# Sliding-window attention with scores and bias in 64x64 tiles of TensorE, over the 192 keys of a half query block

**Profiler page.** One profiled execution on the slowest core, in us unless ns is written; L12 is line 12 of the kernel. 1 busy time (PEld: TensorE's weight loads), 2 busy tenths in 40 slices (PEclk: granted clock), 3 DMA queues, 4 the chain that ended last, 5 costly groups with the idle time before them and its releaser, 6 DMA issues.

```text
span 1250.5 us, 22099 instructions; the slowest of 8 cores (1244.7 to 1250.5 us)
## 1 busy us (share of the span) xinstructions
PE 1210.7 (97%) x7738; PEld 663.3 (53%) x7738; DVE 669.3 (54%) x1382; ACT 397.4 (32%) x720; POOL 127.0 (10%) x210
## 2 busy tenths in 40 slices
PE   5999999999999999999999999999999899999997
PEld 1444444445565566655546544444455566656666
DVE  3457756473287449843371487579634633322226
ACT  3435311551223522233452224442243433001123
POOL 1112120120000000010120000000100000001100
PEclk9999999999999999999999999999999999999999
DMA  8769655496363244452394553346454155555523
GB/s 194 163 124 221 148 114 96 70 112 100 63 128 72 45 84 92 83 90 38 63 118 79 101 114 68 71 90 112 75 80 79 18 121 123 117 104 109 101 36 144
DMA packets 74827, 123.81 MB, mean 99 GB/s; under 512 B 27800, under 2 KB 42552, under 8 KB 74304
## 3 DMA queue, kind: packets, MB, share of 16 engines
q0 software_dynamic: 43632, 80.79, 42.2%
q1 hardware_dynamic: 31088, 41.61, 10.9%
HBM read 186.60 MB, written 18.58 MB: 164 GB/s over the span
## 4 chain that ended last, share of the span: by engine, by line
PE 87%; DVE 4%; DMA 3%; ACT 3%; issue 2%; DVEq 0%; SPq 0%; ACTq 0%; POOLq 0%
PE ps L1141 47%; PE ps L1153 23%; PE ps L1165 2%; PE psy L1354 2%; PE ps L1354 2%; PE psy L1165 2%; DVE hA_s L1587 1%; PE psy L1218 1%; PE ps L1190 1%; DMA xT_s<-xT 1%; DMA wf<-wgu 1%; PE psy L1123 1%; DMA wf<-wd 1%; DVE hB_s L1587 1%; PE ps L1199 1%
## 5 line engine op out<-in xcount | busy, mean ns | idle before, releaser
L1141 PE MATMUL ps<-hB_s,wf 128*128 128x384 bf16 (+1 forms) x2112 | 330.8, 317 | 4.8 <-DMA wf<-wgu 2.5
L1141 PE MATMUL ps<-hA_s,wf 128*128 128x512 bf16 x1376 | 304.8, 381 | 4.1 <-DVE hA_s L1587 2.9
L1153 PE MATMUL ps<-aT_s,wf 128*128 128x512 bf16 (+4 forms) x1628 | 303.6, 342 | 2.3 <-DMA wf<-wd 2.2
L1141 PEld LDWEIGHTS ps<-hB_s,wf 128*128 128x128 bf16 x2112 | 205.9, 98 | 125.4 <-issue 9.3
L1596 DVE TENSOR_TENSOR aT_s<-ps,sg_s 128x512 bf16<-128x512 f32 (+2 forms) x220 | 130.5, 595 | 263.0 <-PE ps L1141 223.9
L1409 ACT ACTIVATE sg_s<-ps 128x512 f32<-128x512 f32 (+2 forms) x220 | 114.1, 522 | 443.2 <-PE ps L1141 432.6
L1153 PEld LDWEIGHTS ps<-aT_s,wf 128*128 128x128 bf16 x1628 | 154.9, 98 | 136.2 <-issue 11.7
L1141 PEld LDWEIGHTS ps<-hA_s,wf 128*128 128x128 bf16 x1376 | 134.2, 98 | 164.7 <-issue 9.9
L1604 DVE SCALAR_TENSOR_TENSOR xT_s<-ps,xT_s 128x512 f32<-128x512 f32 (+4 forms) x168 | 95.9, 573 | 146.5 <-PE ps L1153 146.2
L2061 POOL DMA_DIRECT2D wf<-wgu x87 | 46.6, 536 | 646.2 <-PE ps L1141 492.3
L1393 ACT ACTIVATE hB_s<-xT_s 128x384 bf16<-128x384 f32 (+3 forms) x104 | 47.5, 476 | 75.5 <-DVE xT_s L1604 46.4
(11 more groups left out here) (246 smaller groups left out, 998.2 us busy)
## 6 DMA issues: line engine op xcount, KB each, us to landing
wf<-wgu POOLq DMA_DIRECT2D x87, 512.0 KB, 6.3
wf<-wd POOLq DMA_DIRECT2D x59, 352.0 KB, 4.7
scr_tab<-hB_s SPq DMA_DIRECT2D x8, 512.0 KB, 4.9
hA_s<-scr_tab SPq DMA_DIRECT2D x16, 256.0 KB, 3.4
hB_s<-scr_tab SPq DMA_DIRECT2D x16, 256.0 KB, 3.6
yT<-xT_s SPq DMA_DIRECT2D x8, 512.0 KB, 3.1
xT_s<-xT SPq DMA_DIRECT2D x4, 768.0 KB, 6.7
yT<-xT_s SPq DMA_DIRECT2D x8, 384.0 KB, 2.4
```

The costliest lines, as they stand in the source:

```text
L1141: mm = e.matmul(ps[b][:, :n], w4[:, u, kc, :], m.hs(kc, ti), start=kc == 0, stop=kc == KC - 1)
L1153: mm = e.matmul(ps[b][:, :n], w3[:, jj, :], m.as_(jj, ti)[:, o:o + n], start=jj == 0, stop=jj == NJH - 1)
```

**Starting point.**

| what | value |
|---|---|
| median of 3 runs | 1253.09 us (1251.17 to 1427.4) |
| the profiled execution | 1252.05 us |
| its span, slowest core | 1250.5 us (1244.7 to 1250.5 over the cores) |
| PE busy | 1210.7 us, 97% |
| DVE busy | 669.3 us, 54% |
| ACT busy | 397.4 us, 32% |
| chain that ended last, PE's share | 87% |

**Reference program.**

```python
    kb, vb = band(k), band(v)     # blocks n-1 and n for query block n
    logits = jnp.einsum('bnqgrd,bnkgd->bngrqk', qb, kb).astype(jnp.float32) * (HEAD_DIM ** -0.5)
    d = qi - kj + BLOCK
    valid = (d >= 0) & (d < WINDOW) & ((blk > 0) | (kj >= BLOCK))
    logits = logits + rel_bias_for(d, rel_bias)
    logits = jnp.where(valid[:, None, None], logits, NEG_INF)
    p = sink_probs(logits, sinks)
    out = jnp.einsum('bngrqk,bnkgd->bnqgrd', p.astype(vb.dtype), vb)
```

**Modification.** A slot now handles either s = 0 or s = 1. With s = 0 it scores 128 keys for each of the two half blocks: columns 0 to 255 hold the first half's older block, columns 256 to 511 hold, on the lower 64 partitions, keys 0 to 63 of block n for the first half and, on the upper 64, keys 64 to 127 of block n-1 for the second half. With s = 1 it scores block n for the second half. Bias and scores are issued as matmuls of 64 rows by 64 columns, one for each group g (rows) and each 64 keys c (columns). Values, sink, reciprocal and product are done once per block for both halves: values as 8 matmuls over 128 keys and 8 over 64. The bias table keeps four 64-key tiles per group, loaded by six smaller transfers instead of one.

```diff
@@ attention @@
+        def pv(n):
+            self.add('pv', n, self.bank[6] + self.bank[7])
+            pt[0] = pt[1] = [(S.pv, n)]
...
+            for s in range(2):
+                if s == 0 and prev is not None:
+                    pv(prev)
+                scores(n, s)
+                if s == 0 and prev is not None:
+                    finish(prev)
...
@@ tensor: score @@
-                for g in range(2):
-                    en.after(had[g])
-                    for c in (slice(0, 64), slice(64, 128)):
-                        e.matmul(ps[2 + g][c, 0:nk], m.ident[:, c], m.BT[:, 0:nk // 256, 4 * g:4 * g + 4, 64 * h:64 * h + 64],
-                                 start=True, stop=False, skip_group_check=True)
+                corners = [(c, g) for c in range(2 if n or s else 1) for g in range(2)]
+                for c, g in corners:
+                    gs = slice(64 * g, 64 * g + 64)
+                    if s == 0:
+                        b0, nb = (2 * c, 2) if n else (1, 1)
+                    else:
+                        b0, nb = 2 - c, 1
+                    o = 256 if s == 0 and n == 0 else 0
+                    e.matmul(ps[2 + g][64 * c:64 * c + 64, o:o + 256 * nb], m.ident[gs, 64 - 64 * g:128 - 64 * g], m.bias[gs, b0:b0 + nb],
+                             start=True, stop=False, skip_group_check=True)
...
-                    for g in range(2):
-                        gs = slice(64 * g, 64 * g + 64)
-                        mm = e.matmul(ps[2 + g][:, c0:c0 + 256], m.kT[gs, kb * 128:(kb + 1) * 128], m.q[gs, :, q0:q0 + 64],
-                                      start=False, stop=True, skip_group_check=True)
+                def scored(c, g, key, h, o):
+                    gs = slice(64 * g, 64 * g + 64)
+                    return e.matmul(ps[2 + g][64 * c:64 * c + 64, o:o + 256], m.kT[gs, key:key + 64], m.q[gs, :, q0 + 64 * h:q0 + 64 * h + 64],
+                                    start=False, stop=True, skip_group_check=True)
+                if s == 0:
+                    if n:
+                        for c, g in corners:
+                            scored(c, g, 128 * (n - 1) + 64 * c, 0, 0)
+                    for c, g in corners:
+                        mm = scored(c, g, 128 * (n - 1) + 64 if c else 128 * n, c, 256)
...
+                else:
+                    for c, g in corners:
+                        mm = scored(c, g, 128 * n + 64 * c, 1, 0)
...
@@ tensor: pv @@
+                for h in range(2) if n else (1,):
+                    for den in range(2):
                         for g in range(2):
                             gs = slice(64 * g, 64 * g + 64)
-                            mm = e.matmul(ps[6 + h][gs, 256 * den:256 * den + 256], m.ones1[:, :] if den else m.vtok[:, kb, gs],
-                                          m.pT[2 * h + g][:, c0:c0 + 256], start=den == 0 and kb == kbs[0], stop=kb == n, skip_group_check=True)
+                            mm = e.matmul(ps[6 + h][gs, 256 * den:256 * den + 256], m.ones1[:, :] if den else m.vtok[:, n - 1 + h, gs],
+                                          m.pT[2 * h + g][:, 0:256], start=den == 0, stop=n == 0, skip_group_check=True)
+                for den in range(2):
+                    for h in range(2) if n else (0,):
+                        hs = slice(64 * h, 64 * h + 64)
+                        for g in range(2):
+                            gs = slice(64 * g, 64 * g + 64)
+                            mm = e.matmul(ps[6 + h][gs, 256 * den:256 * den + 256], m.ones1[hs, :] if den else m.vtok[hs, n - h, gs],
+                                          m.pT[g][hs, 256:512], start=n == 0 and den == 0, stop=True, skip_group_check=True)
...
@@ scalar: score and att @@
-                    e.activation(out=m.pT[2 * h + g][:, 0:nk], in_=ps[2 + g][:, 0:nk], func=AF.Exp).then_inc(*S.pexp((n, h, g)))
+                ks, c0, c1 = slice(0, 128 if n or s else 64), 0 if n or s else 256, 256 if s else 512
+                    e.activation(out=m.pT[2 * s + g][ks, c0:c1], in_=ps[2 + g][ks, c0:c1], func=AF.Exp).then_inc(*S.pexp((n, s, g)))
...
-                rt = m.rt[h][:, 0:256]
+                e.activation(out=m.rt[0], in_=m.rt[0], func=AF.Ln).then_inc(*S.lnd(n))
...
@@ vector: att @@
+                e.tensor_tensor(out=rt, in0=m.att[:, :, 1], in1=m.ES[:].unsqueeze(1).unsqueeze(3).to_broadcast([128, 2, 4, 64]), op=add).then_inc(*S.den(n))
+                en.wait_ge(S.rden, n)
+                e.tensor_tensor(out=m.q[:, :, q0:q0 + 128].rearrange("p r (h q) -> p h r q", h=2), in0=m.att[:, :, 0], in1=rt, op=mul).then_inc(*S.attn(n))
...
```

More of the change, by code:

```diff
@@ L241, in alloc @@
         self.bgl = sb("bgl_s", [128, 4], F32)
-        self.BT = sb("BT_s", [128, 2, 8, 128], BF16)
+        self.BT = sb("BT_s", [128, 2048], BF16)
         self.ident = sb("ident_s", [128, 128], BF16)
@@ L256, in alloc @@
         y = self.es.enter_context(nc.psum_tensor("psy", [128, 1024], F32))
+        self.att = y[:, :].rearrange("p (h d r q) -> p h d r q", h=2, d=2, r=4)
         self.ps.append(y[:, 0:512])
@@ L297, in alloc @@
         self.uxs = self.a3[:, 0:4, 1024:1088].rearrange("p k (l b) -> p k l b", l=4)
-        self.cKT = self.BT[:].rearrange("p a h q -> p (a h) q")
+        self.bias = self.BT[:, 0:1024].rearrange("p (b r q) -> p b r q", b=4, r=4)
+        self.cKT = self.BT[:].rearrange("p (b q) -> p b q", q=128)
         self.cV = self.BzR[:].rearrange("p a b r g q -> p (a b r g q)")[:, 0:2048].rearrange("p (b n) -> p b n", n=128)
@@ L307, in alloc @@
         R = self.R = self.mix[:, :].bitcast(F32)
-        self.stage = R[:, 0:2048].rearrange("p (b q) -> p b q", b=16)
+        self.stage = R[:, 0:768].rearrange("p (o r q) -> p o r q", o=3, r=4)
         self.fmask = R[0:8, 2048:2560].rearrange("p (a q) -> p a q", a=2)
@@ L811, in attention, with scores, finish @@
         pt = [list(self.sg[0]), list(self.sg[1])]
[L813 to L824, removed]
+        def scores(n, s):
+            self.add('score', half, n, s, [self.bank[2], self.bank[3]], pt[s])
+            self.bank[2] = [(S.pexp, (n, s, 0))]
+            self.bank[3] = [(S.pexp, (n, s, 1))]
+        def pv(n):
+            self.add('pv', n, self.bank[6] + self.bank[7])
+            pt[0] = pt[1] = [(S.pv, n)]
+        def finish(n):
+            self.add('att', half, n, self.rt[0])
+            self.bank[6] = self.bank[7] = self.rt[0] = [(S.attn, n)]
         prev = None
         for n in range(8 * half, 8 * half + 8):
[L828 to L834, removed]
+            for s in range(2):
[4 more added lines that the diff above has]
+                    finish(prev)
+                if (n, s) == (8 * half + 7, 1):
+                    self.sg = [[(S.pv, n)], [(S.pv, n)]]
                 yield None
-        pv(*prev)
-        finish(*prev)
-        self.sg = [list(pt[0]), list(pt[1])]
+            prev = n
+        pv(prev)
+        finish(prev)
         yield 0.0
@@ L1180, in tensor @@
             elif kind == 'score':
-                half, n, h, had, _ = a
-                q0 = n * 128 + 64 * h - HBASE[half]
+                half, n, s, had, _ = a
+                q0 = n * 128 - HBASE[half]
                 ti = BLK_TILE[n]
-                nk = 512 if n else 256
                 en.wait_ge(S.dma('id'), 0)
                 en.wait_ge(S.setd, 'tables')
-                for g in range(2):
-                    en.after(had[g])
-                    for c in (slice(0, 64), slice(64, 128)):
-                        e.matmul(ps[2 + g][c, 0:nk], m.ident[:, c], m.BT[:, 0:nk // 256, 4 * g:4 * g + 4, 64 * h:64 * h + 64],
-                                 start=True, stop=False, skip_group_check=True)
+                en.after(had[0])
+                en.after(had[1])
+                corners = [(c, g) for c in range(2 if n or s else 1) for g in range(2)]
[8 more added lines that the diff above has]
+                             start=True, stop=False, skip_group_check=True)
                 for r in range(4):
@@ L1195, in tensor @@
                     en.wait_ge(S.kev, (half if kb >= 8 * half else 0, 'k', 0, BLK_TILE[kb]))
-                    c0 = 256 * (n - kb)
-                    for g in range(2):
-                        gs = slice(64 * g, 64 * g + 64)
-                        mm = e.matmul(ps[2 + g][:, c0:c0 + 256], m.kT[gs, kb * 128:(kb + 1) * 128], m.q[gs, :, q0:q0 + 64],
-                                      start=False, stop=True, skip_group_check=True)
-                        if kb == n:
-                            mm.then_inc(*S.score((n, h, g)))
+                def scored(c, g, key, h, o):
+                    gs = slice(64 * g, 64 * g + 64)
+                    return e.matmul(ps[2 + g][64 * c:64 * c + 64, o:o + 256], m.kT[gs, key:key + 64], m.q[gs, :, q0 + 64 * h:q0 + 64 * h + 64],
+                                    start=False, stop=True, skip_group_check=True)
@@ new lines, in tensor @@
+                if s == 0:
[4 more added lines that the diff above has]
```

(66 more changed lines are left out.)

**Forecast.** TensorE's array time was taken to set the pace in the attention between down-projections. From about 1252 us, about 14.5 us less there and 1 to 2 us given back for VectorE's state-space work left 1239 us, range 1232 to 1249.

**Effect.** The kernel now needs 0.62% less time.

The changed kernel takes 1244.31 us (median of 5 runs, 1241.89 to 1245.37) against 1253.09 us: a ratio of 0.9938, 95% interval 0.9923 to 0.9953, or 7.8 us less (6 to 10), and within 2%. The highest runs of some kernels, up to 1479 us (and two of the five of the kernel before), are disturbed ones that ratios and gains leave out, which is why the gain is 7.8 us though the two medians differ by 8.8. The profiled execution took 1245.37 us, its slowest core's span is 1243.8 us. The median of the eight spans went from 1247.8 to 1238.9 us.

What follows compares the result with a forecast made beforehand.

Steps and rivals of the forecast that it cites:

- no change by the 2% bound: Whole kernel: time within 2% of before, chance 0.94; faster by over 2% 0.03, slower by over 2% 0.03.
- four small tiles share the array: Attention between the down-projections: four tiles run at once, 0.12 us per four matmuls of 256 columns.
- the sum per block: TensorE's attention per query block: bias, scores and values together 1.67 us against 2.64, 0.97 us less.
- 0.32 us of bias: Bias matmuls per block: 0.21 + 0.11 = 0.32 us, was 0.86.
- 0.55 of scores: Score matmuls per block: 0.34 us plus about 0.1 at each of two starts, 0.55, was 0.66.
- 0.8 of values: Value matmuls per block: four pairs 0.43 us, two fours 0.25, plus one start, 0.8, was 1.12.
- The step that failed: VectorE's state-space work has less TensorE time to hide behind: 1 to 2 us of the gain given back.
- 14.5 us from TensorE: Attention on TensorE: 0.97 us less per block, about 14.5 us over 15 full blocks and the short first one.
- off the path: VectorE and ScalarE in attention: fewer, wider instructions, claimed to lie off the path; no size given.
- The strongest way to the other side: Attention corners run one after the other: 4.05 us per block against 2.64, kernel near 1274 us; no separate chance given.

**Why the prediction was right, and where its sum was off.**

The forecast was 1239 us, 1232 to 1249, no change by the 2% bound with faster as the likely side; the measured time is 1244.31 us, a gain of 7.8 us where about 13 was forecast.

**The main cause: four small tiles share the array, and the neighbours have the same form.** That was the point on which the prediction hung, and it held. Attention took 2.64 us of TensorE per block before and takes 1.68 now; the forecast was 1.67. The bias carries most of it: with nothing but the bias put back on tiles of 128 rows, of which two fit side by side, a block took 2.37 us and the kernel 1.002 of before, where the changed kernel has 0.994. What is left of the gain per block then, 2.64 - 2.37 = 0.27 us, still has the scores and the values over 64 keys on four small tiles; what the 192 keys or the values done once are worth without small tiles, no run shows.

**The terms were off, and cancelled.** That the sum per block came out to 0.01 us is luck. Forecast were 0.32 us of bias, 0.55 of scores and 0.8 of values; measured were 0.45, 0.33 and 0.90. The values were given one start and need two (0.56 = four pairs at 0.11 and a start; 0.34 = two fours and a start), and the bias with s = 1 needs one that wasn't given (0.23 instead of 0.11). The scores were given about 0.1 us for each of two starts. They need none behind a bias of the same tile form: 0.22 us with s = 0, but 0.34 behind a bias on 128-row tiles. That start appears where the form changes, as between the values over 128 keys and those over 64. The Trainium skill states this in "TensorEngine Tiling (Array Packing)", Key Properties: changing the tiling mode, not just the tile, drains the engine. The rows agree, with 0.11 to 0.12 us for each change. So of the 0.69 us that the bias on 128 rows costs, about half is array time and half, 0.35 us, three more changes of form per block. The gain on the kernel before is another matter: there only one change per block is saved, five instead of six, so by this price (an estimate) some 0.85 of the 0.96 us are the sharing.

**The step that failed: "I give back 1 to 2 us for VectorE's state-space work having less TensorE time to hide behind".** About 5.5 us go back in one place, the handover at the end of the second half's attention, and not for that reason. On one core the changed kernel was 12.5 us ahead when the attention of the prompt's second half was over and 7.0 us ahead 15 us later. TensorE waited 4.9 us for VectorE instead of 1.8, and came out of the wait at the lower of its two clock levels, 1.2 GHz: the granted clock was 0.71 over 10 us, and sixteen matmuls took 5.82 us instead of 3.61. The wait grew mainly because the values of both half blocks, done once per block, hold both exponential buffers up to the end. The feed-forward's next SiLU writes into the same memory, so it waited 3.8 us for them (1.2 once the hold was taken away), and with it the table loads on ScalarE, the products on VectorE and the state-space step behind them. The prediction read the merging as fewer, wider instructions "off the path" and didn't ask which buffers it keeps longer; at the handover VectorE and ScalarE are on the path.

**How that is shown.** With a buffer of its own for half of the last block's exponentials, the changed kernel went from 0.9947 to 0.9898 of before, and the wait to 2.4 us. That is 12.8 us of gain (10 to 16), where 13 was forecast. No run says where the 0.6 us of wait over the 1.8 before come from; the merged instructions in that chain are longer one by one (VectorE's product 0.69 us instead of 0.43), which may be it. With the hold alone put into the kernel before, and its attention untouched, that kernel became 4.9 us slower (1.0039), the wait was 4.0 us and the clock fell behind it on every core. So the lower clock belongs to the wait, not to the small tiles.

**The rest of the sum.** Some 2 us were missing before that place. The forecast had 14.5 us from TensorE, and the lead was 12.5. In the attention stretches TensorE now waits 1.6 us in all for VectorE's residual additions, 0.3 us in the first half and 1.3 at the start of the second (waits of core 7, total, times and longest; the other seven show the same, and before, no core had such a wait of the down-projection):

```profile
PE ps L1158 <- DVE xT_s L1631: 1.6, 2, 1.3
```

This part is VectorE having less time, as forecast, and of the forecast size: at the longer of the two waits, VectorE's instructions up to that addition take 5.7 us in both kernels (from the last product of the state-space output, on core 7), and TensorE now gets there sooner. Behind the handover the lead grew again on that core, from 7.0 to 10.0 us at the end, because its waits for weights were shorter (0.8 us in all instead of 3.8); that differs from core to core and I don't put it down to the change.

**The strongest way to the other side**, corners that run one after the other, near 1274 us, did not come. An attempt to force it by issuing all matmuls of a corner behind each other left the time at 0.9952 of before: the trace shows the corners beside each other all the same. So that price was not measured, and corners running one after the other were not tried in any other way.

**What to carry to other kernels.**

Small matmuls are costed by the tiles that fit side by side and by the changes of tile form between neighbours: here the bias alone on another form cost 0.69 us per block, a third of it in score matmuls that weren't touched. When two steps are merged into one, list the buffers that the merged step keeps longer and who writes them next; a hold on an engine far from the critical one (ScalarE, 31% busy) took about 6 us of a gain of 12.8. And a TensorE wait that grows by a few us can cost more than its length, since the clock behind it may be the lower one.

**What was not expected of the hardware.**

- **Matmuls for different corners did not start in the order of the program.** With all matmuls of a corner issued behind each other, the four bias matmuls were still all under way within the first 0.05 us, and 12 matmuls took 0.44 us, as in the other order. The Trainium skill says in "TensorE: Matmul & The Clock Gate", Part 3: Packing small matmuls (The mechanism), that matmuls start and end strictly in the order of the program and only weight loads are pulled ahead. For tiles of 64x64 in separate corners this trace differs, and the measurement decides.
- **The clock behind a wait.** Where TensorE waits for VectorE at the end of the second half's attention, a wait of 1.8 us had left the clock at full level on every core; 2.4 us lowered it on five of eight, 4.0 and 4.9 us on all eight. Both levels show: 3.61 us for sixteen matmuls at 2.4 GHz, 5.82 us where part of them ran at 1.2 GHz; and behind the same wait of 2.4 us, 3.61 us on a core that kept the clock and 5.30 on one that didn't.
- **A change of tile form costs 0.11 to 0.12 us each time**, shown by the same score matmuls behind two forms of bias (0.22 and 0.34 us).
